# A causal depthwise convolution as banded matmuls: 64x64 tiles over eight time phases in place of 32x32 tiles over four

### What does this kernel compute?

```python
def conformer_conv_branch(h, w_in, dw, dw_b, ln_g, ln_b, w_out):
    p = jnp.einsum('bsd,de->bse', h, w_in)          # 1024 -> 3072
    a, b, z = jnp.split(p, 3, axis=-1)
    u = a * jax.nn.sigmoid(b)
    u = causal_depthwise_conv(u, dw, width=31) + dw_b
    u = layernorm(u, ln_g, ln_b)
    u = jax.nn.silu(u) * jax.nn.silu(z)
    return jnp.einsum('bse,ed->bsd', u, w_out)
# for i in range(4): h = h + branch_i(rmsnorm(h, g_i))
```

### Which lines change?

A tile of 1408 tokens is split into 8 phases of 176 instead of 4 of 352. A channel group has 16 channels instead of 32, and a block has 8 groups; the band has 5 shifts instead of 9. The convolution runs in 64x64 tiles, 80 matmuls of 176 columns a block instead of 144 of 352, in one piece, with two groups of two banks. The matrices are held by halves of a block (`cw[h]`), each built when the block before has used that half. The shuffle of u takes 8 transfers a block instead of 4. v goes from `vph` to DRAM in one transfer and back to `v_ch` in another, in place of 4 transfers within SBUF. The LayerNorm statistics keep 176 columns in both halves of the work; orders and constants follow.

```diff
-P = 4
-S = 352
+P = 8
+S = 176
 TT = P * S
-S0 = (0, 128, 256)
-LEN = (128, 128, 96)
+S0 = (0, 64, 128)
+LEN = (64, 64, 48)
 N = (512, 512, 384)
 XOFF = (0, 4096, 8192)
 NB = 11
 BLK = [(0, i) for i in range(4)] + [(1, i) for i in range(4)] + [(2, i) for i in range(3)]
-NJ = 9
-HC = 8
-GR = 4
-PART = ((0, 1, 2), (3, 4, 5), (6, 7, 8))
-HALF = S // 2
+NJ = 5
+HC = 4
+GR = 8
...
+    vd = nc.dram_tensor("vd", [8, 8, 128, S], BF16, kind="Internal").ap()
...
-        cw = [sb(f"cw{i}", [128, GR * NJ, 32], BF16) for i in range(2)]
+        cw = [sb(f"cw{i}", [128, 4 * NJ, 64], BF16) for i in range(2)]
...
-            def conv(g, e, part):
+            def conv(g, e):
                 n, w = conv_no(g), e % 2
                 t, L, _ = layer(g)
                 lo = s_lo(t, L)
-                if part == 0:
-                    q.wait_ge(d_uph[w], 16 * GR * (4 * n + e // 2 + 1))
-                    if t:
-                        q.wait_ge(a_head, 8 * (n - 2) + e + 1)
-                    q.wait_ge(g_cw, 8 * n + e + 1)
-                    if e == 0:
-                        q.wait_ge(v_u, EVICT[("a", g, 1, 2)])
-                        last = SUM_NO[(t, L, 2) if L or t == 0 else (t - 1, 4, 2)]
-                        wait_read(last)
-                        wait_read(last - 1)
-                    else:
-                        q.wait_ge(v_ph, 8 * n + e)
-                for i in PART[part]:
-                    for r in range(4):
-                        for c in range(4):
-                            mm = q.matmul(out=ps[3 + r][32 * c:32 * c + 32, lo:S],
-                                          lhsT=cw[w][32 * r:32 * r + 32, c * NJ + i, :],
-                                          rhs=uph[w][32 * r:32 * r + 32, c, HC - i + lo:HC - i + S],
-                                          start=(i == 0), stop=(i == NJ - 1), skip_group_check=True)
-                if part == 2:
+                q.wait_ge(d_uph[w], 16 * GR * (4 * n + e // 2 + 1))
+                if t:
+                    q.wait_ge(a_head, 8 * (n - 2) + e + 1)
+                if e == 0:
+                    q.wait_ge(v_u, EVICT[("a", g, 1, 2)])
+                    last = SUM_NO[(t, L, 2) if L or t == 0 else (t - 1, 4, 2)]
+                    wait_read(last)
+                    wait_read(last - 1)
+                else:
+                    q.wait_ge(v_ph, 8 * n + e)
+                for h in range(2):
+                    q.wait_ge(g_cw, 2 * (8 * n + e) + h + 1)
+                    for a in range(2):
+                        for i in range(NJ):
+                            for r in range(2):
+                                for c in range(2):
+                                    gr = 4 * h + 2 * a + c
+                                    mm = q.matmul(out=ps[3 + 2 * a + r][64 * c:64 * c + 64, h * S + lo:h * S + S],
+                                                  lhsT=cw[h][64 * r:64 * r + 64, (2 * a + c) * NJ + i, :],
+                                                  rhs=uph[w][64 * r:64 * r + 64, gr, HC - i + lo:HC - i + S],
+                                                  start=(h == 0 and i == 0), stop=(i == NJ - 1), skip_group_check=True)
                     mm.then_inc(m_conv, 1)
...
-                        src = (vph[e % 2] if i < 2 else sqph)[:, 2 * (i % 2) + half, :]
-                        mm = q.matmul(out=cv(g, ps[7][32 * i:32 * i + 32, 0:S]), lhsT=PM[:, PM_STAT:PM_STAT + 32],
-                                      rhs=cv(g, src), start=(e == 0 and half == 0), stop=(e == NQ - 1 and half == 1))
+                        src = (vph[e % 2] if i < 2 else sqph)[:, :, 2 * (i % 2) + half, :]
+                        o = ps[7][32 * i:32 * i + 32, 0:2 * S].rearrange("r (h s) -> r h s", h=2)
+                        mm = q.matmul(out=cv(g, o), lhsT=PM[:, PM_STAT:PM_STAT + 32], rhs=cv(g, src),
+                                      start=(e == 0 and half == 0), stop=(e == NQ - 1 and half == 1))
...
-                            conv(g, 0, 0)
-                        if (e, c) == (2, 2):
-                            conv(g, 0, 1)
-                            conv(g, 0, 2)
-                        if e >= 3:
-                            conv(g, e - 2, c)
-                        if e >= 3 and c == 1:
-                            stat(g, e - 3)
-                    conv(g, 6, 0)
+                            conv(g, 0)
+                        if (e, c) == (3, 0):
+                            stat(g, 0)
+                        if e >= 3 and c == 0:
+                            conv(g, e - 2)
+                        if e >= 3 and c == 2:
+                            stat(g, e - 2)
+                    conv(g, 6)
                     for i in range(24):
                         c, e = i // 8, i % 8
                         proj_z(g, c, e)
                         if g in (0, 2) and i == 0:
                             fold(g, 15)
-                        if i == 0:
-                            conv(g, 6, 1)
-                            conv(g, 6, 2)
-                            stat(g, 5)
-                        if 2 <= i < 5:
-                            conv(g, 7, i - 2)
-                        if i == 4:
+                        if i == 3:
                             stat(g, 6)
+                            conv(g, 7)
+                        if i == 6:
+                            stat(g, 7)
                         if i == 7:
-                            stat(g, 7)
-                        if i == 8:
                             stat_join(g)
-                        if i == 11:
+                        if i == 10:
                             rows(g, 0)
                             rows(g, 1)
...
-                for gr in range(2, GR):
+                for gr in range(4, GR):
                     q.dma_start(out=uph[w][:, gr, HC + lo:HC + S],
-                                in_=u_sb[(8 * n + e) % 3][32 * gr:32 * gr + 32, :, lo:S]).then_inc(d_uph[w], 16)
+                                in_=u_sb[(8 * n + e) % 3][16 * gr:16 * gr + 16, :, lo:S]).then_inc(d_uph[w], 16)
...
-                            if c == 0 and t and e >= 3:
-                                head(g, e - 1)
-                            if c == 0 and e >= 3:
-                                square_v(g, e - 3)
+                            if c == 1:
+                                if t:
+                                    head(g, e)
+                                if e >= 3:
+                                    square_v(g, e - 2)
+                            if c == 2 and e == 2:
+                                square_v(g, 0)
...
-                    q.wait_ge(d_v[(e - 2) % 8], 64 * (n + (e >= 2)))
-                q.wait_ge(m_conv, 8 * n + e + 1)
-                c0 = P_DWB + j * 32 + e * 4
-                o = cv(g, vph[w])
-                q.tensor_tensor(out=o, in0=cv(g, psum[:, 3:7, 0:S]),
-                                in1=prm[:, c0:c0 + 4].unsqueeze(2).to_broadcast([128, 4, o.shape[2]]),
-                                op=ALU.add).then_inc(v_ph, 1)
+                    q.wait_ge(d_vd[w], 16 * v_writes_before(n, e))
+                q.wait_ge(m_conv, 2 * (8 * n + e + 1))
+                c0 = P_DWB + j * 64 + e * 8
+                o = cv(g, vph[w]).rearrange("r h k s -> r k h s")
+                q.tensor_tensor(out=o, in0=cv(g, psum[:, 3:7, 0:2 * S].rearrange("r k (h s) -> r k h s", h=2)),
+                                in1=prm[:, c0:c0 + 8].rearrange("r (k h) -> r k h", k=4).unsqueeze(3)
+                                .to_broadcast([128, 4, 2, o.shape[3]]), op=ALU.add).then_inc(v_ph, 1)
...
-                        if e >= 2 and c == 2:
+                        if (e, c) == (2, 1):
+                            evict_v(g, 0)
+                        if e >= 3 and c == 0:
                             evict_v(g, e - 2)
...
-                if 8 * n + e >= 2:
-                    q.wait_ge(m_conv, 8 * n + e - 1)
                 q.wait_ge(d_band[w], 16 * (4 * n + e // 2 + 1))
-                q.tensor_tensor(out=cw[w][:].rearrange("r g (c i) -> r g c i", i=P),
-                                in0=band[w][:].rearrange("r (g i) -> r g i", i=P).unsqueeze(2)
-                                .to_broadcast([128, GR * NJ, 32 // P, P]),
-                                in1=prm[:, P_DELTA:P_DELTA + 32].rearrange("r (c i) -> r c i", i=P).unsqueeze(1)
-                                .to_broadcast([128, GR * NJ, 32 // P, P]),
-                                op=ALU.mult).then_inc(g_cw, 1)
+                for h in range(2):
+                    m = 2 * (8 * n + e) + h
+                    if m >= 2:
+                        q.wait_ge(m_conv, m - 1)
+                    q.tensor_tensor(out=cw[h][:].rearrange("r g (c i) -> r g c i", i=P),
+                                    in0=band[w][:, h * 4 * NJ * P:(h + 1) * 4 * NJ * P]
+                                    .rearrange("r (g i) -> r g i", i=P).unsqueeze(2).to_broadcast([128, 4 * NJ, 8, P]),
```

(103 more changed lines are left out.)

33 lines of the change are left out of this document (11 added, 22 removed).

### Where does the old version spend its time?

The page is one execution under the profiler, slowest core; times in us unless marked ns, Lnnn a source line. Parts: engine busy times, 40 slices in busy tenths (PEclk is TensorE's granted clock), DMA queues, the critical chain, the costliest instruction groups (busy, mean ns, idle before and its releaser), DMA issues.

```text
span 1887.2 us, 45813 instructions; the slowest of 8 cores (1879.1 to 1887.2 us)
## 1 busy us (share of the span) xinstructions
PE 1775.6 (94%) x17177; PEld 900.5 (48%) x17324; DVE 1131.4 (60%) x1808; ACT 798.7 (42%) x1417; POOL 447.2 (24%) x509
## 2 busy tenths in 40 slices
PE   3999999999999999999999999999999999989996
PEld 1544445554455544444554444554444455444453
DVE  2334796533788742768642378774276864337875
ACT  5224544322665422553332366552255333236433
POOL 2122501122511022620102261102263010225000
PEclk9999999999999999999999999999999999999998
DMA  9675405286622258820525742325882051561223
GB/s 215 120 137 114 79 12 90 51 157 132 171 46 59 43 138 190 235 46 1 79 48 105 160 119 45 64 38 143 196 234 46 1 79 38 111 132 46 46 35 123
DMA packets 122951, 185.30 MB, mean 98 GB/s; under 512 B 13968, under 2 KB 73616, under 8 KB 118896
## 3 DMA queue, kind: packets, MB, share of 16 engines
q0 software_dynamic: 52032, 116.33, 33.0%
q1 hardware_dynamic: 64368, 60.77, 11.8%
q10 hardware_dynamic: 6336, 5.26, 0.9%
HBM read 208.49 MB, written 20.97 MB: 122 GB/s over the span
## 4 chain that ended last, share of the span: by engine, by line
PE 86%; DVE 5%; issue 4%; DMA 3%; ACT 2%; SPq 0%; POOL 0%; DVEq 0%; ACTq 0%; POOLq 0%
PE ps L579 22%; PE ps L449 22%; PE ps L542 22%; PE ps L559 11%; PE ps L472 5%; DMA x<-x 2%; PE ps L415 1%; PE ps L485 1%; DMA wr<-w 1%; PE ps L528 1%; DVE tmp L1097 1%; DVE slot L988 1%; PE ps L435 1%; DVE phases L1014 1%; ACT L685 0%
## 5 line engine op out<-in xcount | busy, mean ns | idle before, releaser
L542 PE MATMUL ps<-slot,wr 128*128 128x512 bf16 (+4 forms) x2272 | 478.3, 359 | 4.5 <-issue 2.8
L449 PE MATMUL ps<-slot,wr 128*128 128x512 bf16 (+3 forms) x2238 | 465.1, 361 | 15.9 <-issue 6.5
L449 PEld LDWEIGHTS ps<-slot,wr 128*128 128x128 bf16 x2304 | 217.6, 98 | 236.7 <-issue 35.1
L542 PEld LDWEIGHTS ps<-slot,wr 128*128 128x128 bf16 x2304 | 222.6, 98 | 222.8 <-issue 13.8
L1289 POOL DMA_DIRECT2D wr<-w x308 | 166.2, 553 | 669.7 <-PE ps L559 362.5
L1001 DVE SCALAR_TENSOR_TENSOR phases<-tmp,ps 128x512 bf16<-128x512 f32 (+2 forms) x144 | 91.7, 636 | 337.3 <-PE ps L449 263.2
L758 ACT ACTIVATE slot<-ps 128x512 bf16<-128x512 f32 (+4 forms) x288 | 159.2, 553 | 282.0 <-PE ps L542 278.8
L579 PE MATMUL ps<-vreg,wr 128*128 128x512 bf16 (+3 forms) x1152 | 240.4, 369 | 20.0 <-DVE x L1182 20.0
L1182 DVE TENSOR_TENSOR x<-x,ps 128x512 f32<-128x512 f32 (+1 forms) x288 | 179.0, 626 | 118.3 <-PE ps L579 116.4
L1300 POOL TENSOR_TENSOR cw<-band,prm_sb 128x1152 bf16<-128x1152 f32 x48 | 104.8, 2189 | 609.7 <-PE ps L472 601.9
L745 ACT ACTIVATE tmp<-ps 128x512 f32<-128x512 f32 (+2 forms) x144 | 80.2, 557 | 397.1 <-PE ps L449 379.5
(11 more groups left out here) (79 smaller groups left out, 1328.3 us busy)
## 6 DMA issues: line engine op xcount, KB each, us to landing
wr<-w POOLq DMA_DIRECT2D x308, 256.0 KB, 7.7
wr<-wps POOLq DMA_DIRECT2D x48, 256.0 KB, 6.6
vreg<-phases SPq DMA_DIRECT2D x128, 88.0 KB, 6.6
phases<-phases SPq DMA_DIRECT2D x120, 88.0 KB
x<-x POOLq DMA_DIRECT2D x8, 1024.0 KB, 21.9
phases<-x SPq DMA_DIRECT2D x6, 1024.0 KB, 16.8
out<-x POOLq DMA_DIRECT2D x6, 1024.0 KB, 6.0
out<-x POOLq DMA_DIRECT2D x6, 768.0 KB, 6.1
```

What stands on the lines that cost most here:

```text
L449: mm = q.matmul(out=o[:, lo:N[c]], lhsT=wr[:, w, k * 128:k * 128 + 128], rhs=hn(g, c)[:, k, lo:], start=(k == 0), stop=(k == NQ - 1))
L542: mm = q.matmul(out=o[:, lo:N[c]], lhsT=wr[:, w, k * 128:k * 128 + 128], rhs=hn(g, c)[:, k, lo:], start=(k == 0), stop=(k == NQ - 1))
```

### How long did it take before?

| | us |
|---|---|
| median of 3 runs (1887.1 to 2125.1) | 1887.98 |
| profiled execution, its own time | 1888.54 |
| profiled execution, span of the slowest core | 1887.2 |
| TensorE busy | 1775.6 |
| VectorE busy | 1131.4 |
| ScalarE busy | 798.7 |
| GpSimd busy | 447.2 |
| TensorE, share of the chain that ended last | 86% |

### What did the forecast say?

TensorE was taken to bound the kernel, busy 94% of the span. Sum: 1888 - 45 (matmuls) + 8 (statistics) + 15 (transfers) = 1866 us, range 1835 to 1945.

### Faster or slower?

The kernel now needs 1.6% more time.

The changed kernel took 1921.76 us (median, 1909.7 to 1942.52) against 1888.66 us for the kernel before on the same chip: ratio 1.0155, 95% interval 1.0109 to 1.0202. By the ratio it is slower by about 29 us, where 1866 us was predicted. Measured twice more against the kernel before, on other chips or at other times, the ratio was 1.0114 (1.0051 to 1.0177) and 1.0240 (1.0192 to 1.0287). A median is of all executions, while ratios and intervals leave out those in which one die ran slower than the other, so the two can differ by some microseconds.

A forecast was written before the change was run, and what follows sets the result against it.

The forecast's parts named there:

- The allowance for the transfers: Shuffles, the last block's above all, land later because of smaller DMA pieces; 15 us added to the sum.
- The saving of the matmuls: Convolution on TensorE: a block falls from about 2.6 us to 1.65 us, saving 0.95 us x 48 = 45 us.
- The turnaround of the statistics: LayerNorm statistics now stand alone and pay a turnaround of their own, 0.16 x 48 = 8 us back.
- The waits for VectorE before the convolution: Waits before L472, 11.2 us for VectorE, were kept unchanged in the forecast.
- GpSimd off the path: Matrix builds off the chain: about 4.9 us a block, in two halves, within the 6 us or more between convolutions.
- the risk: DMA: 704 B pieces become 352 B, 3072 a block for 1024, with engines already 75 to 91% busy in this stage.
- the prediction's slower case: DMA engines saturate or SyncE issues longer: each block waits about 2.5 us more for its shuffle, 120 us, about 1960 us.

### Why was the prediction wrong?

Forecast were 1866 us, 22 us less; the kernel became slower by 1.55% (1921.76 against 1888.66 us). The time lies inside the stated range of 1835 to 1945 us, but on the other side of the kernel before.

**The main cause.** The 64x64 convolution does save time, but what the change needs to feed it costs more than it saves: 352-byte pieces for the shuffle, v through DRAM, and the order of transfers and matrix builds that goes with them. With the 64x64 matmuls and doubled builds but the old transfers and order, the kernel took 1867.63 us against 1888.48 (ratio 0.9891); the whole change on the same chip took 1936.24 (1.0240). The 69 us between them are the price, and the traces show three items: waits of the convolution for the shuffle, 22 to 36 us a core where the old kernel had none; the half clock (1.2 GHz) right after such waits, where a convolution of 1.58 us takes 2.92; and stretches at a granted clock of 0.8125, about 155 us in a core. The items overlap and don't add up to a sum. The stretches are not the whole of it: in one execution of the changed kernel no core's mean granted clock was below 0.978, and it still took 1900.19 us against 1888.22.

**The step that failed.** The prediction's sum was 1888, less 45 for the matmuls, plus 8 for the statistics, plus 15 for the transfers. The matmuls save 24.5 us, the statistics cost nothing, and in place of the 15 us stand 54 us in the first comparison (29 slower plus 24.5 saved) and 69 us in the one above. The allowance for the transfers is the term that turned the sign; the saving, 20 us too large, took away what would have been left of the gain. The lower clock, part of the 54 and 69 us, stood in the sum at nothing.

**The saving of the matmuls: right in mechanism, twice too large.** The old convolution of a block runs in three pieces of 48 matmuls. The prediction took 0.94 us for two of the three, 2.6 us a block (18 ns a matmul, not the 16 that it names), and so 0.95 us saved a block, 45 us in all. A piece costs 0.72 us, 15 ns a matmul. The distance it read ran to a projection with 15 matmuls in the trace where 16 are issued; the missing record had been counted as time of the convolution. The new form was forecast at 1.65 us a block and takes 1.65 us from start to start, but with some luck: 0.16 of the forecast was a turnaround that had been read from the same missing record. By columns alone the prediction had 1.47 us; what the other 0.18 us are is not shown. The saving is (3 x 0.72 - 1.65) x 48 = 24.5 us, and the form alone gave 25 us (1871.46 against 1896.69).

**The turnaround of the statistics: wrong.** The prediction added 8 us for LayerNorm statistics that stand alone, at 0.16 us a block. That 0.16 us was the missing record again. From their start to the next projection the statistics take 0.41 us in both kernels.

**The waits for VectorE before the convolution, 11.2 us, kept by the prediction: gone.** No core of the changed kernel has any.

**GpSimd off the path: right for the convolution, not for the queue.** A block's builds take 4.9 us as forecast. With each build doubled in the old kernel the time rose by 0.25% (1900.9 against 1896.69), and no convolution waited for it. But in the changed kernel SyncE waits 31 to 38 us a core for builds before it can load the next band, and the next shuffle stands behind that load; in the old kernel there is no such wait. In the first layer the shuffle so starts 5 us after the convolution that frees its buffer, where it started right behind it before. How much of the shuffle's lateness this is was not tried.

**The transfers: the risk was named and priced far too low.** The waits for the shuffle alone are 24.5 us in the slowest core. They fall on 7 of its 48 blocks (5 to 10 in the others) and not evenly on each, as the prediction's slower case had it, with 2.5 us for every block. Two things are shown. First, SyncE reads v back in the same queue that issues the shuffles, and stands before the read until the write has landed, up to 7.5 us at a time. With each read one block later this standing fell from 21 to 31 us a core to 10 to 12 us, and the convolution's waits from 30 us a core to 23 on average; the ratios to the kernel before are 1.0096 and, for the changed kernel beside it, 1.0114, with intervals that overlap, so a gain in time is not shown. Second, transfers land late under load: in the first layer the shuffle takes 14.9 us to land, where the median is 3.6, and that wait stayed with the later reads. With only the transfers changed in the old kernel it took 1954.82 us (1.0300), with the small shuffle alone 1895.74 against 1888.22 (1.0037): in the old order the way through DRAM is the dear one. In that kernel it showed as late v before the LayerNorm, 39.4 us; in the changed kernel, where each write of v stands one step earlier in SyncE's order, little of that is left (7.8 us in the slowest core). How the 69 us divide between shuffle and v in the changed kernel is therefore not shown.

**The clock: not in the forecast at all.** In the profiled execution of the old kernel no core left the full clock but for the short drops to half. In the changed one four, six and eight of the cores held 0.8125 in the three profiled executions. All 20 stretches (two cores had two) set in 7.5 to 10 us after a wait of more than 5 us had ended, 16 of them in the first layer. In kernels without these waits (the new form with doubled builds; the small shuffle alone) no core had such a stretch. That is an association, and the wait alone is not enough: in the first profiled execution all eight cores had a wait of 5 to 7 us at that place and four of them kept the full clock, and the kernel with the later reads had such waits of 5.6 to 8.4 us and no stretch in its profiled execution. What exactly triggers it is open. The Trainium skill, page "TensorE: Matmul & The Clock Gate", section "Seeing it yourself", tells of a peak-current limiter that takes a die to 13/16 of the clock, and says that it depends on the data. The level agrees with the 0.8125 of this trace; that the whole die goes there does not, since in the first profiled execution it was two cores of each die.

Whether the change would win with transfers that land in time was not tried: no kernel was run that has the whole change and none of these waits. The estimate from the two runs with the new form and the old transfers is 21 to 25 us.

### To carry to other kernels

Before a distance between starts in a timeline is taken as a price, count the instructions of the group behind it: a group of 15 where 16 are issued has moved its first start, and here a false gap of 0.22 us, counted for two of a block's three pieces, 96 in all, was 21 us. When TensorE is 94% busy and a faster form needs its operands in a finer layout, price the layout first: land time under the load of that stage and the order in the issuing queue, not the bytes. A queue that issues urgent transfers also makes them wait for whatever it has to wait for ahead of them, here a write that must land before its read and a build on another engine. Read this in the queue's own timeline: the time from issue to landing of a transfer in the chain is not time in which the queue stood.

### What was not expected of the hardware?

A third level of the clock, 0.8125, which a core held for 151 to 161 us each time, with short breaks. The cores that held it ended 13, 17 and 27 us later than the others of the same execution, in the three profiled executions (in the last, cores with two stretches against cores with one). One chip showed only short stretches of it, at most 18 us, in each kernel profiled there, and there the new form still gained its 25 us.

A wait of PE for which the profile names no semaphore: within one convolution of the changed kernel PE stood 5.4 us before the last 3 of 80 matmuls, with "issue" as the only cause. Such waits before the convolution's matmuls are 0.5 to 9.4 us a core in the first profiled execution; the old kernel has 0.5 to 7.3 us of them, none longer than 2.4.
